# Fewer, longer blocks of halo products in the first feed-forward, and a later turn in the second

**Profiler page.** How to read it: one execution, slowest core, us unless ns; L and a number is a source line. 1 busy time by engine, 2 the same in 40 slices (tenths; PEclk the granted TensorE clock), 3 DMA queues, 4 the chain that set the end, 5 groups by cost and what they waited for, 6 DMA issues and landing times.

```text
span 446.1 us, 7902 instructions; the slowest of 8 cores (443.1 to 446.1 us)
## 1 busy us (share of the span) xinstructions
PE 433.5 (97%) x3150; PEld 359.1 (81%) x3150; DVE 315.6 (71%) x537; ACT 273.0 (61%) x423; POOL 2.1 (0%) x11
## 2 busy tenths in 40 slices
PE   6999999999999999999999999999999999999994
PEld 6999888888689776776787767999976878889883
DVE  1867657035746867787679671799967989988983
ACT  3843350124567677576467653669847998869962
POOL 1000000000000000000000000000000000000000
PEclk9899999999999999999999999999999999999999
DMA  7999994052203768685479997986506999999941
GB/s 224 331 274 305 309 341 159 1 187 96 96 1 113 265 239 305 221 269 196 146 275 314 323 336 271 329 290 219 190 3 211 307 343 344 334 353 339 346 159 47
DMA packets 20068, 104.96 MB, mean 235 GB/s; under 512 B 2496, under 2 KB 5440, under 8 KB 8896
## 3 DMA queue, kind: packets, MB, share of 16 engines
q1 hardware_dynamic: 19888, 104.45, 69.5%
q10 hardware_dynamic: 144, 0.00, 0.0%
HBM read 103.93 MB, written 0.52 MB: 234 GB/s over the span
## 4 chain that ended last, share of the span: by engine, by line
PE 94%; DMA 2%; DVE 1%; ACT 1%; issue 1%; SPq 0%; ACTq 0%; DVEq 0%
PE ps L692 14%; PE ps L696 13%; PE ps L693 13%; PE ps L539 9%; PE ps L837 8%; PE ps L493 7%; PE ps L720 7%; PE ps L655 4%; PE ps L866 2%; PE ps L633 2%; PE ps L555 2%; DMA x_raw<-in_x_band 2%; PE ps L939 2%; PE ps L705 1%; PE ps L610 1%; PE ps L591 1%
## 5 line engine op out<-in xcount | busy, mean ns | idle before, releaser
L1456 DVE TENSOR_TENSOR w_lo<-wring,w_hi 128x1024 fp32r<-128x1024 f32 (+1 forms) x144 | 162.4, 1161 | 31.3 <-ACT w_hi L1070 29.0
L1070 ACT ACTIVATE w_hi<-wring 128x1024 fp32r<-128x1024 f32 (+1 forms) x144 | 141.8, 1014 | 52.9 <-PE ps L696 49.8
L692 PE MATMUL ps<-w_hi,h_hi 128*128 128x512 f32 (+1 forms) x188 | 71.7, 381 | 0.0
L696 PE MATMUL ps<-w_hi,h_lo 128*128 128x512 f32 (+1 forms) x188 | 69.9, 372 | 0.0
L693 PE MATMUL ps<-w_lo,h_hi 128*128 128x512 f32 (+1 forms) x188 | 69.8, 372 | 0.0
L692 PEld LDWEIGHTS ps<-w_hi,h_hi 128*128 128x128 f32 x188 | 35.4, 188 | 8.5 <-issue 2.5
L696 PEld LDWEIGHTS ps<-w_hi,h_lo 128*128 128x128 f32 x188 | 35.4, 188 | 6.3
L693 PEld LDWEIGHTS ps<-w_lo,h_hi 128*128 128x128 f32 x188 | 35.4, 189 | 5.7
L692 PE MATMUL ps<-w_hi,a_hi 128*128 128x512 f32 x88 | 35.5, 403 | 0.0
L696 PE MATMUL ps<-w_hi,a_lo 128*128 128x512 f32 x88 | 34.7, 395 | 0.0
L693 PE MATMUL ps<-w_lo,a_hi 128*128 128x512 f32 x88 | 34.7, 394 | 0.0
(11 more groups left out here) (238 smaller groups left out, 662.7 us busy)
## 6 DMA issues: line engine op xcount, KB each, us to landing
wring<-in_w_up SPq DMA_DIRECT2D x40, 1024.0 KB, 8.2
wring<-in_w_dn SPq DMA_DIRECT2D x22, 1024.0 KB, 12.5
wring<-in_w_mix SPq DMA_DIRECT2D x13, 1024.0 KB, 16.4
wring<-in_w_conv SPq DMA_DIRECT2D x8, 1024.0 KB, 9.9
wring<-in_w_up_last SPq DMA_DIRECT2D x8, 512.0 KB, 8.3
wring<-in_w_proj SPq DMA_DIRECT2D x4, 1024.0 KB, 6.3
x_raw<-in_x_band SPq DMA_DIRECT2D x8, 352.0 KB, 11.0
bias<-in_near SPq DMA_DIRECT2D x1, 1024.0 KB, 15.8
```

Source lines behind the costliest of these rows:

```text
L692: pe.matmul(into, x_hi, w_hi[:, buf, cols], start=start, stop=False)
L696: return pe.matmul(into, x_lo, w_hi[:, buf, cols], start=False, stop=stop)
L1070: se.activation(w_hi[:, buf, 0:words], unit_in(j), ACT.Copy).then_inc(hi_ready, 1)
L1456: ve.tensor_tensor(w_lo[:, buf, 0:words], unit_in(j), w_hi[:, buf, 0:words].bitcast(F32), ALU.subtract).then_inc(lo_ready, 1)
```

**Timings so far.**

| what | value |
|---|---|
| time, median of 3 runs | 448.15 us (446.9 to 500.66) |
| time of the profiled execution | 447.87 us |
| its span, slowest core (all cores) | 446.1 us (443.1 to 446.1) |
| TensorE busy | 433.5 us (97%) |
| VectorE busy | 315.6 us (71%) |
| ScalarE busy | 273.0 us (61%) |
| share of TensorE in the chain that ended last | 94% |
| share of DMA in that chain | 2% |
| highest GB/s in a slice of the first feed-forward | 341 |

**Reference program.**

```python
def _conv_module(h, w1, b1, w_dw, b_dw, ln_g, ln_b, w2, b2):
    z = h @ w1 + b1
    a, g = jnp.split(z, 2, axis=-1)
    z = a * jax.nn.sigmoid(g)
    zp = jnp.pad(z, ((0, 0), (CONV_WIDTH - 1, 0), (0, 0)))
    ...

def _swiglu(h, wg, wu, wd):
    return (jax.nn.silu(h @ wg) * (h @ wu)) @ wd

def reference(x, ...):
    for layer in range(DEPTH):
        h = _rmsnorm(x, g_mix[layer])
        ...
        h = _rmsnorm(x, g_ffn[layer])
        x = x + _swiglu(h, f_wg[layer], f_wu[layer], f_wd[layer])
    return _rmsnorm(x, g_final)
```

**Change tried.** The halo's products in the first four groups come in one block of eight k tiles, behind k = 7; in the last two groups they stay in blocks of four. In the down part the blocks end at k = 3, 7, 15 and 21 (before: 3, 7, 11, 15 and 21). The loads and the activation of the halo wait for the blocks counted anew. In the second feed-forward the activations of the first group are transposed after k = 5 of the second group, where it was k = 3, and split one unit after that.

```diff
--- before.py
+++ after.py
@@ -69,8 +69,8 @@
 WARM_UP = 22
 WARM_NORM = 8
 X2_STEP = 5
-HALO_BLOCK = 4
-LAST_HALO = 6
+WIDE_BLOCKS = 4
+DOWN_BLOCKS = (3, 7, 15, 21)
 WHOLE = 4
 GROUP = 512
 GROUPS = -(-D_FF // GROUP)
@@ -289,9 +289,18 @@
         def unit_words(j):
             return splits[j // 2].shape[-1] // 2
 
+        HALO_ENDS = (tuple(NT * g + NT - 1 for g in range(WIDE_BLOCKS))
+                     + tuple(NT * g + k for g in range(WIDE_BLOCKS, GROUPS) for k in (NT // 2 - 1, NT - 1))
+                     + tuple(DOWN + k for k in DOWN_BLOCKS))
+
         def halo_blocks(j):
 
-            return min(j, PROJ_UNIT - LAST_HALO) // HALO_BLOCK + 1
+            return 1 + sum(end < j for end in HALO_ENDS)
+
+        def halo_block(j):
+
+            at = HALO_ENDS.index(j)
+            return range(HALO_ENDS[at - 1] + 1 if at else 0, j + 1)
 
         ffn0_load = len(loads)
         loads += [(w,) + low_of(2 * n) + low_of(2 * n + 1) + (halo_done, halo_blocks(2 * n + 1)) for n, w in enumerate(ffn_loads(0))]
@@ -316,6 +325,9 @@
             return range(g * GROUP // P, (g * GROUP + width_of(g)) // P)
 
 
+
+        def turn_at(layer, g):
+            return 5 if layer and g == 1 else 3
 
         def bank_of(g):
             return 4 - 2 * (g % 2)
@@ -775,16 +787,16 @@
                                                  slice(part * width, (part + 1) * width), k == 0, k == NT - 1,
                                                  (h_lo_ready, layer * NT + k + 1) if g == 0 else None)
                         last.then_inc(unit_done, 1)
-                        if k % HALO_BLOCK == HALO_BLOCK - 1 and layer == 0:
+                        if layer == 0 and j in HALO_ENDS:
                             if g == 0:
                                 pe.wait_ge(chunk_taken, NT)
                                 pe.wait_ge(h_halo_ready, k + 1)
                             elif g >= 2:
                                 pe.wait_ge(a_halo_ready, g - 1)
-                            for i in range(k - HALO_BLOCK + 1, k + 1):
-                                last = halo_products(halo_bank(g), h_halo[:, i, :], j - k + i, i == 0, i == NT - 1)
+                            for i in halo_block(j):
+                                last = halo_products(halo_bank(g), h_halo[:, i % NT, :], i, i % NT == 0, i % NT == NT - 1)
                             last.then_inc(halo_done, 1)
-                        if k == 3 and g:
+                        if g and k == turn_at(layer, g):
                             turn_act(layer, g - 1)
                         if k == 5 and g == 0 and layer == 0:
                             token_stats(1)
@@ -793,8 +805,9 @@
                     pe.wait_ge(a_halo_ready, GROUPS - 1)
 
                 def halo_down(k):
-                    for i in range(min(k // HALO_BLOCK * HALO_BLOCK, FT - LAST_HALO), k + 1):
-                        last = halo_products(DOWN_HALO, a_halo[:, i, :], unit0 + DOWN + i, i == 0, i == FT - 1)
+                    for j in halo_block(DOWN + k):
+                        i = j - DOWN
+                        last = halo_products(DOWN_HALO, a_halo[:, i, :], j, i == 0, i == FT - 1)
                     last.then_inc(halo_done, 1)
 
                 for k, half in steps(FT, DOWN_ENDS[layer]):
@@ -808,7 +821,7 @@
                         last.then_inc(unit_done, 1)
                     elif k == FT - 1:
                         last.then_inc(down_half, 1)
-                    if layer == 0 and ((k % HALO_BLOCK == HALO_BLOCK - 1 and half and k < FT - LAST_HALO) or (k == FT - 1 and not half)):
+                    if layer == 0 and DOWN + k in HALO_ENDS and half == (k < FT - 1):
                         if k == FT - 1:
                             pe.wait_ge(a_halo_ready, GROUPS)
                         halo_down(k)
@@ -1110,7 +1123,7 @@
                     width, n_group = width_of(g), layer * GROUPS + g
                     for k in range(NT):
                         high(unit0 + NT * g + k + UNIT_BUFS)
-                        if k == 4 and g:
+                        if g and k == turn_at(layer, g) + 1:
                             act_high(g - 1)
                         if k == X2_STEP and g == 0 and layer:
 
```

**Estimate beforehand.** TensorE was taken to bound the kernel where the change acts. Switches (1.5 to 1.9 us) and the removed wait (about 1.0 us) gave 2.5 to 2.9 us, taking 448.15 to about 445.5 us, between 443.8 and 447.8 us.

**Effect.** Run time stayed within half a per cent, down by 0.33%.

The changed kernel took 446.59 us (median), the kernel before 448.13 us beside it; the ratio is 0.9967, with a 95% interval of 0.9961 to 0.9973, so 1.5 us less. In two later calls part of the cores ran at a mean granted clock of 0.89 to 0.95 and the program took 480.7 to 482.7 us in the median, so from those calls the text takes stages that ran at full clock, and "cores at full clock": the mean span of all cores of a half of the chip that were granted at least 0.99, over all executions of a kernel.

A forecast was written before the change was run, and what follows sets the result against it.

The forecast's parts named there:

- the four switches: TensorE's changes into and out of the four-column-group form, one per first four up groups; forecast 0.25 to 0.38 us each.
- The sum: Five dropped switches, four in the up groups and one in the down part, together save 1.5 to 1.9 us.
- the whole wait of 0.99 us: Second feed-forward: TensorE's wait for the first group's activations, ready two units (2.7 us) later, so about 1.0 us goes.
- So I expect no wait: Weight loads: four of 1 MB take about 12.3 us, slots come free every 15.5 us or so, hence no wait.
- the same ring: The slots that weight loads go into; they now come free for four loads at once, once in about 15.5 us.

**Why the prediction was nearly right, and what it missed.**

The forecast was 445.5 us, between 443.8 and 447.8; measured were 446.59 us, so a gain of 1.5 us where 2.5 to 2.9 us was forecast.

The main cause of the gain is the four switches that are gone from the up groups. TensorE bounds both feed-forwards, its way from the first product of the first feed-forward to the fourth turn of activations fell from 70.84 to 69.70 us on every core (1.14 us, 0.285 us a switch), and with the up groups' blocks changed alone it fell to the same 69.7 us while the down part and the turns stayed.

The sum put 0.25 us on a switch with transposes behind the dropped block (three of the five) and 0.38 us on one with products behind it (two), and 1.9 us as the upper end. The first held: 0.26 us from turn to turn. The second was too large: 0.32 us in the down part, and 0.36 us for the one in the first group by difference (1.14 less 3 x 0.26). Together the five gave 1.46 us, where 1.5 to 1.9 us was forecast. One block of eight lasts 3.59 us where two of four lasted 3.72, so 0.13 us is inside the block (0.16 forecast) and the rest at its ends. The Trainium skill, page "TensorEngine Tiling (Array Packing)", section "Key Properties", says that "Changing tiling mode (not just tile) drains the TensorE"; the trace agrees as far as it shows a cost, 0.26 to 0.36 us for a change there and back.

The later turn of the second feed-forward was to give the whole wait of 0.99 us. It gave 0.80 us. The step that failed is that two units later the activations "are ready, so about 1.0 us goes too": this looked at the first turn alone. VectorE has no gap between the first group's activations and the second's and ends them 28.5 us after the start of this feed-forward either way, so the second turn got a wait of 0.18 us. The size was off as well: from start to start the old wait had cost 1.2 us and the new one costs 0.4, and with the second group's turn one unit later too the stretch from first to third turn went from 20.41 to 20.00 us.

In the changed parts that makes 2.26 us. The measured 1.5 us is less still, and one reason is that the step "So I expect no wait" was wrong. For TensorE it was right in the up groups: there ScalarE now waits for w_up (16.2 us in 7 waits on the slowest core, and the median load takes 10.6 us to landing where the forecast used 7.6) and TensorE never does, since splits run six units ahead. The forecast let four loads of 1 MB, freed together every 15.5 us, take 12.3 us at 341 GB/s. That rate is not this stage's: it is a slice at 56 to 67 us, the highest in the first feed-forward is 336 and that of the whole page 353, which makes the four loads 12.5 or 11.9 us instead of 12.3 and changes nothing. But the weights of the convolution go through the same ring. Two of their loads waited for the dropped block at k = 11 of the down part and started 7 us later, the DMA engines fell to 12% busy in a stretch that they had filled, and the first w_proj load was late by up to 3.2 us for ScalarE's split, which stands ahead of the convolution's gates. TensorE then waited up to 1.5 and 0.9 us for `acc` and `y_mm`. With ScalarE's first two splits of w_proj one step later in its stream, and the load as late, ScalarE's wait was gone and the convolution part (from the first taps to the first product of w_proj) took 25.27 us, against 25.86 with the splits in place.

How much this costs in the end is smaller than that chain suggests, because a stop of TensorE that is there before the change too goes away with it. With the block at k = 11 in place TensorE stands for up to 1.70 us in the last block of taps (0.66 us in the mean of 40 cores), and the convolution part without this stop takes 24.93 us. With the block dropped it takes 25.81 us without the stop, so the late load costs 0.9 us, but the stop is down to 0.05 us: on the 15 cores, in four profiles, where ScalarE waited over 2 us for w_proj, it was not seen. That leaves 0.27 us (25.86 against 25.59), about the 0.32 us that the switch saves. The times agree that the down part's piece is close to nothing. With that block dropped from the kernel before, the mean span of the cores at full clock (granted 0.99 or more) stayed where it was (444.14 us against 444.12); with it put back in the changed kernel this span rose by 0.25 us (442.43 against 442.18) and the program took 445.66 us against 445.14, with intervals that overlap. Why the stop goes when TensorE has waited ahead of it was not tried.

What stays open is the size within a few tenths. The same two kernels gave a gain of 1.5 us (0.9961 to 0.9973) in the first comparison and of 2.7 us between medians (445.14 against 447.81 us; 0.9932 to 0.9959) in another call. The changed stages agree to 0.05 us in all profiles wherever the clock was full; what differs is the way to the first feed-forward (146.19 us in the mean of one profile of the changed kernel, 145.56 in the other), where nothing was changed, and the convolution part (26.02 and 25.87 us). No run shows why the first of these scatters. The sum that one would expect is 2.26 less 0.27, 2.0 us, between the two measurements.

**What to carry to other kernels.**

Putting matmuls that use column groups into fewer, longer blocks was worth 0.26 to 0.36 us here for each block less, in stages where TensorE has no gaps. But a block that also frees buffers sets when the loads behind it start: follow the ring to the stage after next, not only to the next user, and look at what stands behind a wait for a load in an in-order engine. When a wait is removed by doing the waiting work later, look at the next use of the same engine as well; its stream may be full. And take what a wait costs TensorE from start to start: a listed 0.18 us cost 0.4. When a part scatters from core to core, look for one piece that explains it before comparing means; here it was one stop.

**What the runs showed of the hardware that was not expected.**

TensorE stops for 0.3 to 1.7 us inside one block of 64 products with no semaphore between them, often longer on one core of two neighbours (cores 1 and 3 with 1.7 us, core 0 with 0.3 and core 2 with none, in the second profile of the kernel before). The place belongs to the program and not to the time: it is behind the 43rd product in the kernels whose up groups have blocks of four, and behind the 44th in those with blocks of eight, on all 41 cores that show it. Each time TensorE goes on 1.3 to 1.6 us after a packet of 16 KB of the instruction queue has ended (on core 3 that packet runs from 323.43 to 324.51 us, and TensorE goes on at 325.89), however long the stop. So a late block of instructions would fit. It is not shown: on one core without a stop TensorE passed that place 0.9 us after such a packet, and no run moved the instructions alone. The Trainium skill, page "Runtime: NRT & Kernel Launch", section "Instruction fetch mechanics", says that instructions come in blocks by a DMA queue of the engine and that the cost of a boundary is mostly hidden. If the stop is such a boundary, it wasn't hidden here.
